# Scores of the prompt attention on 64 rows of the array instead of 128

## The chip, the cores and the metric

The kernel runs on one core of one Trainium2 chip. The metric is the device time of one execution in microseconds (us), the median of several runs. TensorE is called PE below (its weight loads PEld), VectorE DVE, ScalarE ACT, GpSimd POOL, and the queue that issues the transfers SP.

## What is computed

The reference is one inference step of a small decoder: one state-space layer (with its scan), then one attention layer, for a prompt of 1024 tokens and for 8 sequences of 8 new tokens each. The change touches only the prompt's attention. Its core in the reference is:

```python
DILATION_GROUPS = ((128, 1), (512, 4), (2048, 16))
...
    for gi in range(N_DGROUPS):
        window, dil = DILATION_GROUPS[gi]
        k, v = kv_groups[gi]
        n_keys = window // dil + 1
        idx = rows_groups[gi][:, None] - dil * jnp.arange(n_keys, dtype=jnp.int32)[None, :]
...
        s = jnp.einsum('bqkrd,bqjkd->bqkrj', qg, kg).astype(jnp.float32)
        s = jnp.where(valid[None, :, None, None, :], s, -jnp.inf)
        lse = jax.nn.logsumexp(s, axis=-1)
        pr = jnp.exp(s - lse[..., None])
        o = jnp.einsum('bqkrj,bqjkd->bqkrd', pr.astype(vg.dtype), vg)
```

There are 16 heads of 64 elements, which share 4 key and value heads. The contraction of a score therefore runs over 64 elements.

## The kernel before, in words

The prompt's attention is part of section 4. It is cut into 24 units: three dilation groups, times eight blocks of 128 queries. In a unit the 16 heads are taken two at a time, in 8 steps. Eleven units look at two blocks of 128 keys (`kind` is FULL, 256 columns of keys), thirteen at one block (OWN, 128 columns). Section 4 goes on with the attention of the new tokens ("sample"), which shares no tile of the change.

A step works on two heads, x = 0 and x = 1, whose 64 elements lie in rows 0 to 63 and 64 to 127 of the turned tiles. For step `st0`, TensorE does in order:

- the scores of step `st0` (L1236): for each of the two heads one matmul, with the turned queries `qT` as weights and the turned keys `kT` streamed. Both tiles have 128 rows. `qT` holds two copies of each pair of heads; in copy x the other head's 64 rows are zero, so that a contraction over all 128 rows gives head x alone. The two matmuls write two banks.
- the transposes of the exponentials of step `st0 - 2` (L1201), 2 or 4 of them;
- the products with the values of step `st0 - 3` (L1218), 2 or 4 of them;
- in steps 1, 3 and 5, transposes for the next unit: 2 for the keys (L1188), then twice 4 for the queries (L1192).

Every operand is f32. Such a matmul is two weight loads and two passes in the profile, so that 384 score matmuls show as 768 records; a transpose is one of each.

The other engines follow. DVE adds the mask and takes the maximum, once a head (L1136), negates it (L1140), and copies the turned exponentials of step `st0 - 2` out of bank 6 (L1120). There is one such bank: the next transposes wait for that copy. ACT takes the exponential, once a head (L1067), and copies what was turned for the next unit: the keys (L1032), and twice the queries (L1036). For the queries that is two copies each time, of 64 rows by 512 columns. POOL copies a block of keys (L1007). At the start of section 4 POOL also writes zeros into `qT` (L997, twice) and into `qz` (L999), the tile of the new tokens' queries.

SP issues in order, for each unit, the loads of queries, keys and values, the stores of an earlier unit, and in four units the loads of the new tokens' queries (L930, behind a wait for the zeros of `qz`); in the last two units it loads the caches of the first sequences.

Of the kernel before, what the change touches and what calls it, by code (L numbers as in the profile page):

```python
# [25 lines left out]
P = 128  # L26
# [26 lines left out]
AH, KVH, REP = 16, 4, 4  # L53
# [77 lines left out]
def trunk_kernel(nc, a, o, s):  # L131

    outer = ExitStack()
    with outer:
# [9 lines left out]
        bank = outer.enter_context(nc.psum_tensor("bank", [P, 8, 512], F32))  # L144
# [8 lines left out]
        h = keep("h", [P, NT, D])  # L153
# [24 lines left out]
        sb = sb_in(s1)  # L178
# [105 lines left out]
        def alone(eng):  # L284


            eng.sem_inc(q["waits_passed"], 1)
# [78 lines left out]
        sb = sb_in(sout)  # L366
# [90 lines left out]
        sb = sb_in(s2)  # L457
# [118 lines left out]
        sb = sb_in(s3)  # L576
# [240 lines left out]
        sb = sb_in(s4)  # L817
        HP = AH // 2
# [2 lines left out]
        kn = sb("kn", [P, 2, KVH * HD])  # L821
        vv = sb("vv", [P, 2, 2, KVH * HD])
        kT = sb("kT", [P, 2, KVH // 2, 2, P])
        qT = sb("qT", [P, 2, HP, 2, P])
        win = sb("win", [P, 2 * P])
        pair = sb("pair", [P, P])
        sc = sb("sc", [P, 4, 512])
        pT4 = sb("pT4", [P, 2, 512])
        mxs = sb("mxs", [P, 2, 2 * AH])
# [75 lines left out]
        def section4_sync(sp):  # L905
# [16 lines left out]

            def load_queries(kv):

                sp.wait_ge(f4["zeroed"], 3)
                for x in range(kv * REP, (kv + 1) * REP):
                    for g in range(NGR):
                        at = (x // (2 * REP) * 2 * REP + x % REP * 2 + kv % 2) * HD
                        src = s["q"][SEQ:TOK, g, at:at + HD].rearrange("(s t) d -> t s d", t=DSEQ)
                        sp.dma_start(qz[x * DSEQ:(x + 1) * DSEQ, :, g, kv // 2, (kv % 2) * HD:(kv % 2 + 1) * HD], src).then_inc(f4["qz_landed"], 16)  # L930
# [61 lines left out]

        def section4_gpsimd(pool):
            meet(pool, 4)
            for x in range(2):
                other = slice(64 * (1 - x), 64 * (1 - x) + 64)
                pool.memset(qT[other, :, :, x, :], 0.0).then_inc(f4["zeroed"], 1)  # L997
                pool.wait_ge(f4["zeroed"], x + 1)
            pool.memset(qz, 0.0).then_inc(f4["zeroed"], 1)  # L999

            def body(i, un, kind, before, nth):
                if un < UN - 1:
                    nx = un + 1
                    pool.wait_ge(f4["tr_ready"], turn_of(i, 6, 3 * un + 1))
                    pool.wait_ge(f4["s_full"], turn_of(i, 32, 16 * un))
                    alone(pool)
                    pool.tensor_copy(kT[:, nx % 2, :, 0, :], kT[:, un % 2, :, 1, :]).then_inc(f4["kp_ready"], 1)  # L1007

            units4(pool, body)
            pool.wait_ge(f4["qz_landed"], 16 * AH * NGR)  # L1010
            pool.wait_ge(f4["t_full"], HP * UN)

            def pick(i, d):

                if d > 1 or i is not None:
                    pool.wait_ge(f4["ktr_full"], turn_of(i, 14, 7 * max(0, d - 1)))
                alone(pool)
                pool.tensor_copy(qzs[:, d % 2, :, :, :], qz[:, bass.ds(turn_of(i, 2, d), 1), :, :, :].rearrange("p s g a d -> p (s g) a d")).then_inc(f4["qzs_ready"], 1)

            sequences(pool, pick)  # L1020

        def section4_scalar(act):
            meet(act, 4)

            def take(i, un, part):

                sl = un % 2
                act.wait_ge(f4["tr_full"], turn_of(i, 6, 3 * un + part + 1))
                if part == 0:
                    if un:  # L1030
                        act.wait_ge(f4["kp_ready"], turn_of(i, 2, un - 1))
                    act.copy(kT[:, sl, :, 1, :], bank[:, 7, 0:2 * P].rearrange("p (h n) -> p h n", h=2)).then_inc(f4["tr_ready"], 1)  # L1032
                else:
                    for x in range(2):
                        hs_ = slice(64 * x, 64 * x + 64)
                        last = act.copy(qT[hs_, sl, 4 * (part - 1):4 * part, x, :], bank[hs_, 7, :].rearrange("p (h n) -> p h n", h=4))  # L1036
                    last.then_inc(f4["tr_ready"], 1)

            def hand_out(i, un, part):

                sl = un % 2
                act.wait_ge(f4["pv_done"], turn_of(i, 16, 8 * un + 4 * (part + 1)))
                if un > 1 and part == 0:
                    act.wait_ge(ub_stored[sl], turn_of(i, 64, 64 * (un // 2)))
                act.copy(ub[:, sl, part * 512:(part + 1) * 512], bank[:, 4 + part, :]).then_inc(f4["u_taken"], 1)

            act.wait_ge(f4["zeroed"], 2)
            for part in range(3):
                take(None, 0, part)

            def body(i, un, kind, before, nth):
                sl = un % 2
                n = kind * P
                for j in range(HP):
                    st0 = HP * un + j
                    if j in (2, 4, 6) and un < UN - 1:
                        take(i, un + 1, j // 2 - 1)
                    if j == 3 and un:
                        hand_out(i, un - 1, 1)
                    if j == 7:  # L1060
                        hand_out(i, un, 0)
                    act.wait_ge(f4["masked"], turn_of(i, 16, st0 + 1))
                    if j == 0 and un > 1:
                        act.wait_ge(ub_stored[sl], turn_of(i, 64, 64 * (un // 2)))
                    for x in range(2):
                        v = sc[:, st0 % 4, 256 * x:256 * x + n]
                        last = act.activation(v, v, ACT.Exp, bias=nmx[:, sl, head(j, x):head(j, x) + 1],  # L1067
                                              accum_out=mxs[:, sl, AH + head(j, x):AH + head(j, x) + 1])
                    last.then_inc(f4["p_ready"], 1)

            units4(act, body)
            hand_out(None, UN - 1, 1)


            def turned(i, d, k):
                act.wait_ge(f4["ktr_full"], turn_of(i, 14, 7 * d + k + 1))
                b = bank[:, 6 + (7 * d + k) % 2, :]
                if k < 5:
                    kTs_copy(act, k, b)
                elif k == 5:  # L1080
                    act.copy(qTs[:, 0:2, :, :].rearrange("p g a n -> p (g a) n"), b.rearrange("p (x n) -> p x n", x=4)).then_inc(f4["ktr_ready"], 1)
                else:
                    act.copy(qTs[:, 2, :, :], b[:, 0:2 * P].rearrange("p (x n) -> p x n", x=2)).then_inc(f4["ktr_ready"], 1)

            def kTs_copy(act, k, b):
                if k < 4:

                    at = P + NEW + 2 * k * P
                    act.copy(kTs[:, :, at:at + 2 * P], b.rearrange("p (a n) -> p a n", a=2)).then_inc(f4["ktr_ready"], 1)
                else:  # L1090
                    act.copy(kTs[:, :, 0:P + NEW], b.rearrange("p (a n) -> p a n", a=2)[:, :, 0:P + NEW]).then_inc(f4["ktr_ready"], 1)

            for k in range(7):
                turned(None, 0, k)

            def sample(i, d):
                act.wait_ge(f4["ss_masked"], turn_of(i, 2, d + 1))
                act.activation(ssc[:, :], ssc[:, :], ACT.Exp, bias=st4[:, 4:5], accum_out=st4[:, 5:6]).then_inc(f4["se_ready"], 1)
                if d < NSEQ - 1:
                    for k in range(7):  # L1100
                        turned(i, d + 1, k)
                act.wait_ge(f4["rd_ready"], turn_of(i, 2, d + 1))
                act.wait_ge(f4["so_full"], turn_of(i, 2, d + 1))
                act.wait_ge(f4["os_stored"], turn_of(i, 32 * AH, 16 * AH * d))
                for kv in range(KVH):
                    ps = slice(32 * kv, 32 * kv + 32)
                    last = act.activation(osb[ps, d % 2, :], bank[ps, 0, kv * HD:(kv + 1) * HD], ACT.Copy, scale=st4[ps, 6:7])
                last.then_inc(f4["so_ready"], 1)

            sequences(act, sample)  # L1110
# [66 lines left out]
        def section4_tensor(pe):  # L1177
# [48 lines left out]
            def body(i, un, kind, before, nth):  # L1226
                sl, n = un % 2, kind * P
# [3 lines left out]
                for j in range(HP):  # L1231
                    st0 = HP * un + j
                    if st0 > 1:
                        pe.wait_ge(f4["masked"], turn_of(i, 16, st0 - 1))
                    for x in range(2):
                        pe.matmul(bank[:, 2 * (st0 % 2) + x, 0:n], qT[:, sl, j, x, :],  # L1236
                                  kT[:, sl, j // REP, 2 - kind:2, :].rearrange("p a n -> p (a n)"), start=True, stop=True).then_inc(f4["s_full"], 1)
                    if st0 > 1:
                        turn_scores(i, st0 - 2, kind if j > 1 else before)
                    if st0 > 2:  # L1240
# [76 lines left out]
        sb = sb_in(s5)  # L1317
# [784 lines left out]
```

## Time and profile before

| | |
|---|---|
| time, 3 runs | 3067.69, 3072.85, 3075.02 us (median 3072.85) |
| profiled execution | span 3063.7 us from first to last instruction; no time of its own is given beside it |
| TensorE busy | 2584.1 us (84% of the span), mean granted clock 0.918 |
| prompt attention | from about 2107 us (first scores) to about 2500 us of the span |

The span leaves out what lies before the first and after the last instruction; the median of the runs is 9.15 us above it and the lowest run 4.0 us. In a timeline, a row is a run of like instructions on one engine: its start, the time from the first one's start to the last one's end, the line, the operation, what is written and read, the shape (for a matmul, rows and columns of the array first, then the streamed tile) and the count. The time of a single matmul record contains its latency, so the pace of TensorE is read from start to start.

### The profile page before, as it was taken

The page shows a single profiled execution, that of the slowest core. Times are in us where ns is not written, and L with a number is a line of the kernel's source. Part 1 is how long each engine was busy: PE and PEld are TensorE (multiplying, and loading weights), DVE is VectorE, ACT ScalarE, POOL GpSimd, SP SyncE. Part 2 cuts the span into 40 slices and gives each one's busy share as a digit, 9 for nine tenths or more (in the row PEclk, how much of TensorE's full clock was granted, in tenths as well). Part 3 has the DMA queues.
Part 4 walks back from the last instruction along what each step waited for, and adds up shares of the span by engine and source line. Part 5 has one row for each costly group of instructions (what it writes and reads, how often), then busy time and mean ns, then how long its engine had stood idle before and what let it go on. Part 6 is the DMA issues. An engine that isn't in the chain of part 4 may idle for free. (4 is left out here: it accounts for less than half of the span.)

```text
span 3063.7 us, 39009 instructions
## 1 busy us (share of the span) xinstructions
PE 2584.1 (84%) x12966; PEld 2094.8 (68%) x12966; DVE 1443.2 (47%) x3019; ACT 1013.6 (33%) x2082; POOL 387.2 (13%) x270
## 2 busy tenths in 40 slices
PE   4899899899899499688696999997989877758588
PEld 3876776776776377466585788886888765536466
DVE  3455465465455223321652677713666641157321
ACT  3244244244244212411321222214667752210310
POOL 0023023023023000000120233301000000011000
PEclk8899899899999799799797999998999988879799
DMA  3111211211211733300123122222333463332201
GB/s 96 59 39 42 77 40 38 82 45 42 82 38 36 242 96 96 104 0 15 70 98 115 60 74 99 74 76 77 77 80 91 97 172 103 90 128 103 90 1 58
DMA packets 213958, 237.69 MB, mean 78 GB/s; under 512 B 25255, under 2 KB 155167, under 8 KB 212792
## 3 DMA queue, kind: packets, MB, share of 16 engines
q1 hardware_dynamic: 213816, 235.82, 25.4%
q8 instruction: 86, 1.41, 0.2%
q14 instruction: 56, 0.46, 0.1%
HBM read 174.88 MB, written 64.69 MB: 78 GB/s over the span
## 5 line engine op out<-in xcount | busy, mean ns | idle before, releaser
L696 PE MATMUL bank<-wh,uH 128*128 128x512 f32 x792 | 310.5, 392 | 11.1 <-DVE wl L628 8.9
L697 PE MATMUL bank<-wl,uH 128*128 128x512 f32 x792 | 310.1, 392 | 0.0
L698 PE MATMUL bank<-wh,uL 128*128 128x512 f32 x792 | 309.9, 391 | 0.0
L1934 PE MATMUL bank<-uH,wxh 128*128 128x364 f32 (+1 forms) x576 | 193.3, 336 | 14.9 <-issue 10.0
L1067 ACT ACTIVATE sc<-sc,nmx 128x128 f32<-128x128 f32 (+1 forms) x384 | 169.7, 443 | 103.3 <-DVE nmx L1140 102.2
L1936 PE MATMUL bank<-uH,wxl 128*128 128x364 f32 (+1 forms) x576 | 192.1, 334 | 5.4 <-issue 5.4
L1935 PE MATMUL bank<-uL,wxh 128*128 128x364 f32 (+1 forms) x576 | 192.5, 334 | 0.0
L696 PEld LDWEIGHTS bank<-wh,uH 128*128 128x128 f32 x792 | 150.0, 189 | 42.7 <-issue 11.4
L349 PE MATMUL bank<-cst,u 128*128 128x128 f32 (+1 forms) x360 | 74.6, 382 | 115.7 <-DVE u L327 112.3
L698 PEld LDWEIGHTS bank<-wh,uL 128*128 128x128 f32 x792 | 149.9, 189 | 31.4
L697 PEld LDWEIGHTS bank<-wl,uH 128*128 128x128 f32 x792 | 149.9, 189 | 31.1
L1236 PE MATMUL bank<-kT,qT 128*128 128x128 f32 (+1 forms) x768 | 165.1, 339 | 1.3 <-ACT qT L1036 1.3
L566 PE MATMUL bank<-wgh,uH 128*128 x288 | 125.3, 435 | 30.5 <-DVE square L535 18.0
L349 PEld LDWEIGHTS bank<-cst,u 128*128 128x128 f32 (+1 forms) x360 | 61.4, 205 | 129.4 <-DVE u L327 80.1
L1218 PE MATMUL bank<-vv,pT 128*128 128x64 f32 x1120 | 148.6, 269 | 0.1
L750 POOL TENSOR_TENSOR hs<-hs,mhalf 128x8 f32<-128x8 f32 (+1 forms) x54 | 108.5, 2009 | 287.2 <-DVE hs L782 287.2
L1218 PEld LDWEIGHTS bank<-vv,pT 128*128 128x128 f32 x1120 | 142.4, 194 | 0.5 <-DVE pT L1120 0.3
L1136 DVE CUSTOM_DVE_ANT_0 sc<-bank,win 128x256 f32<-128x256 f32 (+1 forms) x256 | 88.0, 381 | 104.6 <-PE bank L1236 92.1
L535 DVE TENSOR_TENSOR square<-square,bank 128x512 f32<-128x512 f32 (+1 forms) x36 | 24.7, 686 | 226.9 <-ACT square L517 226.9
L1948 PE MATMUL bank<-wzh,uH 128*128 128x512 f32 x288 | 126.0, 438 | 6.2 <-ACT raw L1696 6.2
L1934 PEld LDWEIGHTS bank<-uH,wxh 128*128 128x128 f32 x576 | 111.0, 193 | 21.5 <-issue 16.5
L1236 PEld LDWEIGHTS bank<-kT,qT 128*128 128x128 f32 x768 | 118.8, 198 | 6.6 <-ACT qT L1036 1.7
(289 smaller groups left out, 5715.2 us busy)
## 6 DMA issues: line engine op xcount, KB each, us to landing
yin<-scratch_yT SPq DMA_DIRECT2D x18, 1024.0 KB, 5.7
wr<-in_a_in_w SPq DMA_DIRECT2D x8, 2048.0 KB, 9.6
wx<-in_m_in_w SPq DMA_DIRECT2D x26, 512.0 KB, 3.8
scratch_q<-u SPq DMA_DIRECT2D x48, 256.0 KB, 2.0
qn<-scratch_q SPq DMA_DIRECT2D x48, 256.0 KB, 3.5
scratch_u<-ub SPq DMA_DIRECT2D x48, 256.0 KB, 2.9
u<-scratch_u SPq DMA_DIRECT2D x24, 512.0 KB, 5.0
h<-in_x_prompt SPq DMA_DIRECT2D x2, 4096.0 KB, 19.6
```

The source lines that it names most:

```text
L349: last = pe.transpose(bank[:, 2 * (t % 2) + f // 4, (f % 4) * P:(f % 4) * P + r], u[0:r, t % 2, f * P:(f + 1) * P], ident[0:r, 0:r])
L566: pe.matmul(gate_bank, uH[:, kk, cs], whigh, start=(kk == 0), stop=False)
L696: pe.matmul(bank[:, 4 + t % 3, :], high, whigh, start=(k == 0), stop=False)
L697: pe.matmul(bank[:, 4 + t % 3, :], high, wlow, start=False, stop=False)
L698: last = pe.matmul(bank[:, 4 + t % 3, :], low, whigh, start=False, stop=(k == KT - 1))
L1067: last = act.activation(v, v, ACT.Exp, bias=nmx[:, sl, head(j, x):head(j, x) + 1], accum_out=mxs[:, sl, AH + head(j, x):AH + head(j, x) + 1])
L1218: last = pe.matmul(bank[:, 4 + hd // 8, (hd % 8) * HD:(hd % 8 + 1) * HD], pT4[:, st0 % 2, (x * kind + k) * P:(x * kind + k + 1) * P], vv[: ...
L1236: pe.matmul(bank[:, 2 * (st0 % 2) + x, 0:n], qT[:, sl, j, x, :], kT[:, sl, j // REP, 2 - kind:2, :].rearrange("p a n -> p (a n)"), start=T ...
L1934: pe.matmul(to, wxh[:, f % 2, k, :], uH[:, k, c0:c1], start=(k == 0), stop=False)
L1935: pe.matmul(to, wxh[:, f % 2, k, :], uL1[:, k, c0:c1], start=False, stop=False)
L1936: last = pe.matmul(to, wxl[:, f % 2, k, :], uH[:, k, c0:c1], start=False, stop=(k == KT - 1))
L1948: pe.matmul(bank[:, 4, :], uH[:, k, ts], wzh[:, k, :], start=(k == 0), stop=False)
```

## The change

Each score matmul takes only the 64 rows of its own head, as weights and as streamed keys. The zero halves have no use then, and `qT` holds one copy of the turned queries instead of two. The two copies of ACT become one copy of all 128 rows. The zeroing of `qT` goes, and with it the waits for it. An unused tile `gap4` keeps the other tiles at their addresses.

```diff
-        qT = sb("qT", [P, 2, HP, 2, P])
+        qT = sb("qT", [P, 2, HP, P])
...
+        sb("gap4", [P, 2 * HP * P])
...
-                sp.wait_ge(f4["zeroed"], 3)
+                sp.wait_ge(f4["zeroed"], 1)
...
-            for x in range(2):
-                other = slice(64 * (1 - x), 64 * (1 - x) + 64)
-                pool.memset(qT[other, :, :, x, :], 0.0).then_inc(f4["zeroed"], 1)
-                pool.wait_ge(f4["zeroed"], x + 1)
             pool.memset(qz, 0.0).then_inc(f4["zeroed"], 1)
...
-                    for x in range(2):
-                        hs_ = slice(64 * x, 64 * x + 64)
-                        last = act.copy(qT[hs_, sl, 4 * (part - 1):4 * part, x, :], bank[hs_, 7, :].rearrange("p (h n) -> p h n", h=4))
-                    last.then_inc(f4["tr_ready"], 1)
+                    act.copy(qT[:, sl, 4 * (part - 1):4 * part, :], bank[:, 7, :].rearrange("p (h n) -> p h n", h=4)).then_inc(f4["tr_ready"], 1)
...
-            act.wait_ge(f4["zeroed"], 2)
...
                     for x in range(2):
-                        pe.matmul(bank[:, 2 * (st0 % 2) + x, 0:n], qT[:, sl, j, x, :],
-                                  kT[:, sl, j // REP, 2 - kind:2, :].rearrange("p a n -> p (a n)"), start=True, stop=True).then_inc(f4["s_full"], 1)
+                        rows = slice(64 * x, 64 * x + 64)
+                        pe.matmul(bank[:, 2 * (st0 % 2) + x, 0:n], qT[rows, sl, j, :],
+                                  kT[rows, sl, j // REP, 2 - kind:2, :].rearrange("p a n -> p (a n)"), start=True, stop=True).then_inc(f4["s_full"], 1)
```

## Rows read from the trace of the kernel before

**Rows 1.** The page, part 1: busy time of each engine.

```profile
PE 2584.1 (84%) x12966; PEld 2094.8 (68%) x12966; DVE 1443.2 (47%) x3019; ACT 1013.6 (33%) x2082; POOL 387.2 (13%) x270
```

**Rows 2.** Stretches: us, then each engine's busy us (instructions); clock, DMA.

```profile
2160.00:2210.00 50.00, 49.99 (x371) 45.20 (x371) 34.78 (x129) 32.85 (x104) 0.80 (x2) 1.00 0.34 83
...
2410.00:2460.00 50.00, 42.31 (x353) 39.33 (x351) 33.43 (x187) 40.30 (x152) 1.60 (x4) 1.00 0.44 105
```

**Rows 3.** Groups by shape: count, busy us, mean ns; idle before.

```profile
L1218 PE MATMUL bank<-vv,pT 128*128 128x64 f32 x1120 | 148.6, 269 | 0.1
...
L1236 PE MATMUL bank<-kT,qT 128*128 128x256 f32 x352 | 94.4, 391 | 0.0
...
L1236 PE MATMUL bank<-kT,qT 128*128 128x128 f32 x416 | 70.8, 296 | 1.3 <-ACT qT L1036 1.3
...
L1036 ACT COPY qT<-bank 64x512 f32<-64x512 f32 x96 | 55.4, 577 | 3.8 <-PE bank L1192 2.4
```

**Rows 4.** Timeline of TensorE, units that see two blocks: start, us.

```profile
2179.80 1.03 PE L1236 MATMUL bank<-kT,qT 128*128 128x256 f32 x4
...
2180.67 0.60 PE L1201 MATMUL bank<-cst,sc 128*128 128x128 f32 x4
...
2181.11 1.00 PE L1218 MATMUL bank<-vv,pT 128*128 128x64 f32 x8
...
2181.95 1.08 PE L1236 MATMUL bank<-kT,qT 128*128 128x256 f32 x4
```

**Rows 5.** Timeline, units that see one block.

```profile
2451.15 0.41 PE L1201 MATMUL bank<-cst,sc 128*128 128x128 f32 x2 [0.40 <-DVE pT L1120]
...
2454.36 0.41 PE L1201 MATMUL bank<-cst,sc 128*128 128x128 f32 x2 [0.40 <-DVE pT L1120]
...
2455.00 0.66 PE L1236 MATMUL bank<-kT,qT 128*128 128x128 f32 x4
...
2455.50 0.38 PE L1201 MATMUL bank<-cst,sc 128*128 128x128 f32 x2
...
2455.89 0.29 DVE L1136 CUSTOM_DVE_ANT_0 sc<-bank,pair 128x128 f32<-128x128 f32 x1 [0.56 <-PE bank L1201]
...
2456.61 0.42 DVE L1120 COPY pT<-bank 128x256 f32<-128x256 f32 x1
...
2457.18 0.41 PE L1201 MATMUL bank<-cst,sc 128*128 128x128 f32 x2 [0.40 <-DVE pT L1120]
```

**Rows 6.** Timeline of TensorE, sample attention, around 24-row matmuls.

```profile
2524.66 0.60 PE L1309 MATMUL bank<-ck,pTs 128*128 128x256 f32 x2
2525.18 0.69 PE L1309 MATMUL bank<-nk,pTs 24*128 24x256 f32 x2
2525.81 0.70 PE L1309 MATMUL bank<-ck,pTs 128*128 128x256 f32 x2
```

**Rows 7.** Timeline of TensorE, scan, from 64-row to 128-row matmuls.

```profile
302.33 0.72 PE L2026 MATMUL bank<-u,xdtd 64*128 64x128 f32 x5
302.98 0.66 PE L2017 MATMUL bank<-cst,raw 128*128 128x128 f32 x4
303.57 1.07 PE L2032 MATMUL bank<-h0T,u 128*64 128x512 f32 x2
```

**Rows 8.** What TensorE waited for, 2107 to 2500: total us, times, longest.

```profile
PE bank L1188 <- DMA kn<-scratch_kv: 21.4, 6, 8.0
PE bank L1201 <- DVE pT L1120: 16.6, 49, 0.9
```

**Rows 9.** Timeline, before the first scores.

```profile
2103.62 1.17 ACT L1036 COPY qT<-bank 64x512 f32<-64x512 f32 x2 [1.21 <-PE bank L1192]
...
2104.84 1.11 PE L1192 MATMUL bank<-cst,qn 128*128 128x128 f32 x4 [1.26 <-ACT qT L1036]
```

**Rows 10.** Stretches of the scan with 64-row matmuls; clock last but two.

```profile
295.00:300.00 5.00, 5.00 (x28) 2.92 (x28) 2.76 (x4) 1.17 (x2) 0.00 (x0) 1.00 0.38 105
...
312.00:320.00 8.00, 7.08 (x31) 4.56 (x30) 3.15 (x5) 0.00 (x0) 0.00 (x0) 0.50 0.17 47
```

## The prediction, written before the changed kernel was run

> **What bounds the kernel now.** I read the page first: TensorE is busy 84% of the span [rows 1], so a change of its work can show. The change touches only the prompt's attention, so I cut that stage into stretches. In the units that see two key blocks TensorE is busy 49.99 us of 50; in those that see one block 42.31 of 50, with ACT at 40.30 and DVE at 33.43 [rows 2]. These are two different limits, and I price them apart.
>
> The units with two blocks (11 units, 88 steps; 352 score passes of 256 columns) run at TensorE's pace: four score passes take 2180.67 - 2179.80 = 0.87 us, four transposes 0.44, eight value passes 0.84, together 2.15 us a step [rows 3, 4]. A pass of 256 columns is therefore 0.217 us, which is the stream itself (about 0.213); the weights load beneath it. The value passes have 64 columns (a stream of 0.053) but come every 0.105 to 0.111: there the weight load sets the pace, and so it does in the score passes of 128 columns, where load and stream are both about 0.11.
>
> The units with one block (13 units, 104 steps; 416 passes of 128 columns) are a loop over engines. Two steps take 2457.18 - 2454.36 = 2.82 us, and 2454.36 - 2451.15 = 3.21 where query transposes for the next unit lie in between [rows 5]. The loop: transposes (2454.36), values, scores (2455.00), mask on DVE (2455.89), copy out of bank 6 (2456.61), next transposes (2457.18). Of every two score groups one is in the loop; the other runs while DVE works, and TensorE then idles 0.40 us. In this stage TensorE waited 16.6 us in 49 such places for that copy, and 21.4 us in 6 places for keys from memory [rows 8].
>
> **The change, part by part.** *The switch of rows.* After the change every step goes from 128-row work to 64-row work and back, which it never did before. The trace has this elsewhere. In the sample attention two passes of 256 columns start at 2524.66 and stream to 2525.09; the next ones, on 24 rows, load their weights at 2525.18: 0.09 later, and not beneath the stream. Their stream ends 0.107 + 2 x 0.213 later, at 2525.71, and the next 128-row weights load at 2525.81 [rows 6]. The scan shows the same with 64 rows: five passes from 302.33 at 0.111 end at 302.89, the 128-row transposes begin their load at 302.98 [rows 7]. So a switch costs a drain of 0.093 us, and the load of the new weights is bare: 0.107 for an f32 operand, 0.055 for a transpose (in [rows 7] 0.055 + 4 x 0.109 + 0.093 = 0.58 of the 0.59 between 302.98 and 303.57).
>
> A rule of the Trainium skill stands beside this: in "TensorEngine Tiling (Array Packing)", section "Key Properties", a change of tiling mode, as against a change of tile, drains TensorE. The trace agrees, with 0.09 us each time.
>
> In a step:
> - into the scores, after values: the last value pass (0.053), the drain (0.093), the load (0.107) = 0.253 to the first score stream, where it is 0.111 now: +0.142. After transposes (steps 2, 4, 6): 0.109 + 0.093 + 0.107 = 0.309 where it is 0.109: +0.200.
> - out of the scores: drain 0.093 and transpose load 0.055: +0.148.
> - round trip: 0.290 in five steps of eight, 0.348 in three; mean 0.312 us.
>
> *What two halves of the array give back.* The two heads now use different rows and write different banks, so their passes may run side by side. No row shows this. The bounds are nothing, and head 1 wholly beneath head 0, which is 2 x 0.213 = 0.427 us with 256 columns. In all rows passes start in program order and, on one set of rows, a stream apart. The order is head 0 first pass, head 0 second, head 1 first, head 1 second; head 1's first can start with head 0's second at best, and its second must follow its first. That hides one pass of four: 0.213. I take this middle value. With 128 columns the loads keep their pace of 0.107, nothing is hidden, and I take 0 (at most 0.213, if the loads of the two halves too go side by side).
>
> Two blocks: 88 x (0.312 - 0.213) = +8.7 us. Bounds: 88 x 0.312 = +27.5 with no overlap, 88 x (0.312 - 0.427) = -10.1 with all.
>
> One block: the score group in the loop comes after transposes in three of four pairs of steps. For such a pair TensorE's added work is 0.290 + 0.348 = 0.638, less its idle 0.40 = 0.24, which is more than the 0.200 in the loop. In the fourth pair 0.580 - 0.40 = 0.18 against 0.142. A unit: 3 x 0.24 + 0.18 = 0.90 us; 13 units: +11.7 us. Bounds: 0 if loads also overlap, and 13 x 8 x 0.312 = +32 if the idle time hides nothing.
>
> *ACT's copies.* 96 copies of 0.577 us become 48: 27.7 us less ACT time [rows 3]. A copy of 128 rows by 512 columns should take as long as one of 64, since the columns are the same. With two blocks ACT isn't in TensorE's way: nothing. With one block a late exponential delays transposes that mostly wait for DVE's copy anyway [rows 8]: -1 us, bounds 0 and 13 x 2 x 0.58 = -15. Before the first scores both pairs are bare, TensorE waiting each time for ACT (1.26 us in [rows 9]): 2 x 0.58 = -1.2 us.
>
> *POOL's zeros.* The two memsets of `qT` and ACT's wait go. They lie beneath the first loads: the first copy of turned queries is at 2103.62 [rows 9], behind the keys' landing and turning. Nothing; if the loads came sooner the 3.65 us of POOL would count. SP's wait for `qz` ends sooner, and no load stands there by then: nothing.
>
> *Waits for memory.* Six waits for keys take 21.4 us, the longest 8.0 [rows 8]. Their loads are issued some five steps ahead, and steps that get longer between issue and need are paid out of the wait: three long waits x about 6 steps x 0.1, and a little in the short ones: -3 us (bounds -1, -6).
>
> Sum: 8.7 + 11.7 - 1 - 1.2 - 3 = +15.2 us, against a span of 3063.7: 3078.9. The median of the runs lies 9.15 us above the span, so I forecast 3072.85 + 15.2 = 3088.
>
> **The rivals.**
> - *No overlap of the heads.* Nothing in the trace shows two streams at once. Two blocks cost 27.5 instead of 8.7: +34, 3107 us.
> - *A balance.* If the loads of the two halves overlap as well, the one-block units cost about 1 instead of 11.7; +4.5, 3077 us, which can't be told from no change.
> - *Faster.* Head 1's two passes both run beneath head 0's. A step's scores then take half their time; it decides in favour once more than 0.312 us a two-block step is hidden. Two blocks -10.1, one block about 0, copies -2.2, memory waits 0: about -12, 3060 us. Against it stands the order of starts in every row. The Trainium skill has this in "TensorEngine Tiling (Array Packing)", section "Theoretical Speedup": up to 2x where one small dimension is at most 64. No run here shows that.
> - *The clock.* After waits the scan's 64-row stretch ran at a granted clock of 0.50 (1.2 GHz) from 312 to 320, while a busy one from 295 to 300 kept 1.00 (2.4 GHz) [rows 10]. If the one-block units fell to half, about 10 us of TensorE work in each would double and some 100 us be lost: 3170. The stretch at 1.00, on 64 rows, speaks against it.
>
> **How the numbers follow.** Forecast case (overlap of one pass) 0.47; no overlap 0.20; balance 0.16; faster 0.12; clock 0.05. What a measurement of this kernel can tell from no change is 0.3%, 9.2 us. The forecast case reaches from +5 to +26 (the one-block term between 5 and 20), so that some 0.08 of its 0.47 falls within 9.2 us. Slower: 0.39 + 0.20 + 0.05 = 0.64. Same: 0.08, of the balance 0.12, of the faster case 0.02 = 0.22. Faster: 0.14. The range leaves out the clock case and the outer halves of the no-overlap and faster cases: 3064 to 3110.
>
> **What would show it.** In the changed trace: score passes as 64*128; their first weight load about 0.09 us after the last value stream ends, and the transposes' load 0.09 after the last score stream. With overlap, the four score starts of a two-block step lie at 0, 0.21, about 0.21 and 0.43 after the first; without, 0.21 apart throughout. A two-block step of about 2.25 us with overlap, 2.46 without. Two one-block steps about 3.0 us instead of 2.82. 48 copies of about 0.58 us. The forecast is wrong if the switch between these modes costs less here than in the scan, if head 1 starts together with head 0, or if the clock in this stage falls.

## The result and the profile after

The changed kernel takes 3100.36 us (median of 4 runs, 3098.0 to 3105.16) against 3073.93 before. The ratio is 1.0094, with a 95% interval from 1.0068 to 1.012: slower by 26 us, inside the range of the forecast and 12 us above its middle. The profiled execution took 3098.0 us; its span is 3096.2 us, at a mean granted clock of 0.895 where it was 0.918.

Part 1 of the page of the changed kernel: TensorE (PE) is busy 52 us longer than before [rows 1], ACT 29 us less.

```profile
PE 2636.2 (85%) x12966; PEld 2102.5 (68%) x12966; DVE 1445.6 (47%) x3019; ACT 984.9 (32%) x2034; POOL 383.8 (12%) x268
```

L1236 of before is L1230 now, L1036 is L1031, L1201 is L1194, L1218 is L1211, L1192 is L1185, L1007 is L1004. POOL's copy of a block of keys comes once a unit, when the last scores of the unit before it are done, and so it marks the start of each unit. Its rows in the changed kernel, for units 1, 4, 5, 17, 18, 21 and 22:

```profile
2125.77 0.40 POOL L1004 COPY kT<-kT 128x256 f32<-128x256 f32 x1 [16.95 <-PE bank L1230]
...
2177.96 0.40 POOL L1004 COPY kT<-kT 128x256 f32<-128x256 f32 x1 [17.56 <-PE bank L1230]
2195.97 0.40 POOL L1004 COPY kT<-kT 128x256 f32<-128x256 f32 x1 [17.60 <-PE bank L1230]
...
2395.20 0.40 POOL L1004 COPY kT<-kT 128x256 f32<-128x256 f32 x1 [13.22 <-PE bank L1230]
2416.97 0.40 POOL L1004 COPY kT<-kT 128x256 f32<-128x256 f32 x1 [21.38 <-PE bank L1230]
...
2473.70 0.40 POOL L1004 COPY kT<-kT 128x256 f32<-128x256 f32 x1 [18.50 <-PE bank L1230]
2492.58 0.40 POOL L1004 COPY kT<-kT 128x256 f32<-128x256 f32 x1 [18.49 <-PE bank L1230]
```

The same rows of the kernel before, for units 1, 17 and 22, and then all score matmuls of both kernels with their first and last start:

```profile
2118.73 0.40 POOL L1007 COPY kT<-kT 128x256 f32<-128x256 f32 x1 [15.72 <-PE bank L1236]
...
2396.96 0.40 POOL L1007 COPY kT<-kT 128x256 f32<-128x256 f32 x1 [12.91 <-PE bank L1236]
...
2466.40 0.40 POOL L1007 COPY kT<-kT 128x256 f32<-128x256 f32 x1 [11.87 <-PE bank L1236]
...
L1236 PE MATMUL bank<-kT,qT x768: 275/376/635, 2107.2 to 2498.5; 128*128 128x128 f32 x104, 128*128 128x256 f32 x88
...
L1230 PE MATMUL bank<-kT,qT x768: 272/417/793, 2111.9 to 2530.0; 64*128 64x128 f32 x104, 64*128 64x256 f32 x88
```

That cuts the stage in four:

| stretch | before, us | after, us | difference |
|---|---|---|---|
| first scores to unit 1 (unit 0, one block) | 11.5 | 13.9 | +2.4 |
| unit 1 to unit 17 (all two-block units, five of one block) | 278.2 | 269.4 | -8.8 |
| unit 17 to unit 22 (five units of one block) | 69.4 | 97.4 | +27.9 |
| unit 22 to the last scores (two units of one block) | 32.1 | 37.4 | +5.3 |
| stage | 391.3 | 418.1 | +26.8 |

Unit by unit, the eleven two-block units take 10.0 us less together, and the five one-block units between them 0.2 to 0.3 us more each. So the change won where the forecast had it lose, and lost in the last third of the stage. The rest of the span is 6 us longer: the first scores start 4.7 us later, and what follows the last ones takes 1.0 us more. No run shows where most of that comes from.

Where it won: TensorE's timeline in a two-block unit, and its weight loads at the second group of scores.

```profile
2184.88 1.00 PE L1211 MATMUL bank<-vv,pT 128*128 128x64 f32 x8
2185.81 0.70 PE L1230 MATMUL bank<-kT,qT 64*128 64x256 f32 x4
2186.53 0.63 PE L1194 MATMUL bank<-cst,sc 128*128 128x128 f32 x4
2187.00 1.00 PE L1211 MATMUL bank<-vv,pT 128*128 128x64 f32 x8
2187.84 0.61 PE L1185 MATMUL bank<-cst,qn 128*128 128x128 f32 x4
2188.38 0.70 PE L1230 MATMUL bank<-kT,qT 64*128 64x256 f32 x4
2189.01 0.66 PE L1194 MATMUL bank<-cst,sc 128*128 128x128 f32 x4
...
2188.37 0.30 PEld L1230 LDWEIGHTS bank<-kT,qT 64*128 64x128 f32 x4 [0.17 <-issue]
```

A group of scores takes 2189.01 - 2188.38 = 0.63 us from its first weight load to the next group's, where it was 0.87 [rows 4]. That is one bare load of 0.107, two streams of 0.213 and a drain of 0.093: four passes in the time of two. The four weight loads are done within 0.30 us; one after the other, 0.107 apart and 0.18 long, they would take 0.50, so they overlap too. A narrow window shows which passes run together. It covers the first 0.23 us of the group and holds two passes:

```profile
2188.38 0.49 PE L1230 MATMUL bank<-kT,qT 64*128 64x256 f32 x2
```

They start 0.007 us apart, the next two 0.320 later (the bare load, which the first records include, and a stream). It is the first pass of both heads, then the second of both: in the trace only the last two records raise the semaphore that each matmul raises at its end.

Where it lost: stretches of the changed kernel. The columns are us, then busy us and instructions of PE, PEld, DVE, ACT and POOL, then the granted clock, the DMA share and GB/s.

```profile
2160.00:2210.00 50.00, 49.47 (x388) 39.44 (x386) 36.89 (x136) 30.09 (x104) 1.21 (x3) 1.00 0.30 74
2401.00:2537.00 136.00, 131.63 (x625) 108.72 (x625) 58.73 (x326) 64.42 (x250) 3.62 (x7) 0.50 0.39 96
```

In unit 17 TensorE waits 4.4 us for unit 18's keys, until 2403.2 us. (The expectations below call them unit 17's; they are turned one unit ahead of their use.) In this wait, at 2401 us, the granted clock falls to 0.50 (1.2 GHz), and it stays there for 136 us, to the end of the prompt attention, while TensorE is busy 131.6 us of it. In the kernel before the clock fell at the same wait and came back to 1.00 (2.4 GHz) after 6.8 us:

```profile
2403.00:2410.00 7.00, 5.09 (x25) 5.10 (x26) 2.04 (x12) 2.17 (x9) 0.00 (x0) 0.53 0.16 49
2410.00:2471.00 61.00, 51.20 (x427) 47.59 (x425) 40.92 (x228) 50.01 (x188) 2.00 (x5) 1.00 0.51 127
```

At half the clock a one-block step is no longer a loop over engines; TensorE alone sets it. TensorE in the changed kernel, without idle time in any row:

```profile
2427.74 0.80 PE L1230 MATMUL bank<-kT,qT 64*128 64x128 f32 x4
2428.47 0.69 PE L1194 MATMUL bank<-cst,sc 128*128 128x128 f32 x2
2428.96 0.96 PE L1211 MATMUL bank<-vv,pT 128*128 128x64 f32 x4
2429.84 0.80 PE L1230 MATMUL bank<-kT,qT 64*128 64x128 f32 x4
2430.57 0.69 PE L1194 MATMUL bank<-cst,sc 128*128 128x128 f32 x2
```

A step takes 2430.57 - 2428.47 = 2.10 us, where two took 2.82 [rows 5], and a unit 18.9 us instead of 12.3 to 13.3.

The waits of TensorE in the stage, for [rows 8]: the waits for DVE's copy shrank from 16.6 us to 8.1. Those for keys show as 28.2, but the longest of them, 12.8 us, is the one before the first scores, which the window of [rows 8] leaves out (11.8 us in the kernel before). Without it the six waits for keys fell from 21.4 us to 15.4.

```profile
PE bank L1181 <- DMA kn<-scratch_kv: 28.2, 7, 12.8
PE bank L1194 <- DVE pT L1113: 8.1, 26, 0.5
```

ACT's copies of the turned queries, for [rows 3]: one copy of 128 rows takes 573 ns, as one of 64 rows did (577).

```profile
L1031 ACT COPY qT<-bank 128x512 f32<-128x512 f32 x48 | 27.5, 573 | 7.6 <-PE bank L1185 7.5
```

### The profile page after: what moved, and what is told of

Same layout as the page of the kernel before. It is cut to its first block and busy times, and to the rows that moved or that the text cites. A ratio compares the mean times of both kernels' runs of the same rounds, so it can differ in the third digit from the quotient of the medians.

```text
span 3096.2 us, 38959 instructions
## 1 busy us (share of the span) xinstructions
PE 2636.2 (85%) x12966; PEld 2102.5 (68%) x12966; DVE 1445.6 (47%) x3019; ACT 984.9 (32%) x2034; POOL 383.8 (12%) x268
## 5 line engine op out<-in xcount | busy, mean ns | idle before, releaser
L1211 PE MATMUL bank<-vv,pT 128*128 128x64 f32 x1120 | 170.6, 295 | 0.0
L1211 PEld LDWEIGHTS bank<-vv,pT 128*128 128x128 f32 x1120 | 167.8, 223 | 0.0
L566 PE MATMUL bank<-wgh,uH 128*128 x288 | 127.5, 443 | 30.4 <-DVE square L535 18.0
L1230 PE MATMUL bank<-kT,qT 64*128 64x128 f32 (+1 forms) x768 | 132.2, 429 | 0.7 <-ACT qT L1031 0.7
L1194 PE MATMUL bank<-cst,sc 128*128 128x128 f32 x560 | 117.2, 322 | 9.6 <-DVE pT L1113 8.1
```

Source lines behind the costliest of these rows:

```text
L566: pe.matmul(gate_bank, uH[:, kk, cs], whigh, start=(kk == 0), stop=False)
L1211: last = pe.matmul(bank[:, 4 + hd // 8, (hd % 8) * HD:(hd % 8 + 1) * HD], pT4[:, st0 % 2, (x * kind + k) * P:(x * kind + k + 1) * P], vv[: ...
L1230: pe.matmul(bank[:, 2 * (st0 % 2) + x, 0:n], qT[rows, sl, j, :], kT[rows, sl, j // REP, 2 - kind:2, :].rearrange("p a n -> p (a n)"), star ...
```

## The experiments

Two theories stood against each other. Clock: the two-block units gain, and all of the loss is that TensorE's clock doesn't come back in one-block units with 64-row scores. Switch: drains and bare loads cost more than the heads give back. Runs of one kernel spread by 20 us and more in some series (the kernel before from 3051.9 to 3086.2), so ratios with their intervals and the units in the traces are read together.

### 64-row scores in the two-block units alone

```diff
-                        pe.matmul(bank[:, 2 * (st0 % 2) + x, 0:n], qT[:, sl, j, x, :],
-                                  kT[:, sl, j // REP, 2 - kind:2, :]...
+                        rows = slice(64 * x, 64 * x + 64) if kind == FULL else slice(0, P)
+                        pe.matmul(bank[:, 2 * (st0 % 2) + x, 0:n], qT[rows, sl, j, x, :],
+                                  kT[rows, sl, j // REP, 2 - kind:2, :]...
```

(on the kernel before, which keeps its zero halves and both copies)

> The kernel before, with 64-row scores in the eleven two-block units alone; the one-block units keep 128 rows, zero halves and both copies. Clock theory (the changed kernel loses its time only because TensorE's granted clock stays at 0.50 in the last one-block units): the two-block units take 17.85 us instead of 18.7, 11 x 0.85 = 9 us less than before, about 3065, and the stretch behind 2401 us comes back to 1.00 as in the kernel before. Switch theory (drains and bare weight loads, as the prediction summed them, cost more than the two heads give back): 9 to 27 us more than before, 3082 to 3101.

Measured: 3065.76 us, ratio 0.998 (0.9953 to 1.0007). The stage takes 383.4 us instead of 391.3. Two-block units, and the stretch behind the wait:

```profile
2172.73 0.40 POOL L1007 COPY kT<-kT 128x256 f32<-128x256 f32 x1 [17.55 <-PE bank L1237]
2190.73 0.40 POOL L1007 COPY kT<-kT 128x256 f32<-128x256 f32 x1 [17.60 <-PE bank L1237]
2208.57 0.40 POOL L1007 COPY kT<-kT 128x256 f32<-128x256 f32 x1 [17.44 <-PE bank L1237]
...
2404.00:2465.00 61.00, 51.44 (x429) 47.82 (x427) 41.04 (x229) 50.35 (x189) 2.00 (x5) 1.00 0.52 129
```

The units are those of the changed kernel (18.0 and 17.84 us), and the clock is back at 1.00. The switch theory wanted at least +9 us.

### 64-row scores in the one-block units alone

The same edit with `kind == OWN`.

> The kernel before, with 64-row scores in the thirteen one-block units alone. Clock theory: the granted clock falls to 0.50 in the wait near 2403 us and stays there to the end of the prompt attention, as in the changed kernel: about 26 + 9 = 35 us more than before, 3109. Switch theory: the one-block term of the prediction alone, +12 us, 3086, at a granted clock that returns to 1.00.

Measured: 3110.1 us, ratio 1.0127 (1.0071 to 1.0183): +37 us, as the clock theory has it. The stretches:

```profile
2414.00:2465.00 51.00, 49.44 (x235) 40.33 (x236) 21.56 (x120) 27.81 (x100) 0.81 (x2) 0.50 0.33 80
2466.00:2496.00 30.00, 25.38 (x210) 20.51 (x210) 21.05 (x115) 24.71 (x95) 1.21 (x3) 1.00 0.50 131
2496.00:2540.00 44.00, 37.15 (x176) 31.32 (x177) 15.20 (x86) 18.27 (x68) 1.60 (x2) 0.50 0.46 110
```

One detail was not expected: at 2466 us the clock did come back, in the midst of one-block units, and held for 30 us until the next wait for keys. Such units were seen at either level.

### The single copy alone

```diff
-                        rows = slice(64 * x, 64 * x + 64)
+                        rows = slice(0, P)
```

(on the changed kernel)

> The changed kernel, but each score matmul takes all 128 rows of the single copy of the turned queries, so the scores of both heads of a pair are summed (the separation of the heads is left out). What is left of the change is the single ACT copy and the missing zeros. Prediction's term: 2 us less than before, 3071, spans of one-block units as before (12.3 and 13.9 us). Rival, ACT sets the pace in one-block units: up to 15 us less, 3058. Clock: back to 1.00 behind the wait near 2403 us in both.

Measured: 3075.49 us in one run, the stage 391.3 us as before. One-block units take 12.78 and 12.27 us (POOL's copies at 2448.15, 2460.93 and 2473.20), and the clock returned 6.8 us after the wait. Halving ACT's copies, 28 us of its time, is worth nothing in the stage: ACT was not in the way.

### Both heads on one half of the rows

```diff
-                        rows = slice(64 * x, 64 * x + 64)
+                        rows = slice(0, 64)
```

(on the changed kernel)

> The changed kernel, but both heads of a pair take rows 0 to 63, so head 1's scores are replaced by head 0's. The switches of rows stay, the overlap of the heads can't be. If the overlap is what the changed kernel gains in the two-block units: score passes a stream apart, a step about 2.15 + 0.35 = 2.5 us, a unit about 21 us instead of 17.85, 30 us and more above the changed kernel. If passes on one set of rows overlap just as well: as the changed kernel. Clock: if it is the halved rows that keep it down, it stays at 0.50 in the last one-block units here too; if it is the shorter time that overlapped scores take, it comes back to 1.00.

Measured: 3386.47 us in one run, far above what any theory gave. The clock stood at 0.50 from 2089.5 us for 737 us, through two-block and one-block units alike:

```profile
2160.00:2826.00 666.00, 665.94 (x2493) 543.82 (x2493) 234.98 (x1058) 228.97 (x815) 9.60 (x22) 0.50 0.22 53
...
2300.19 2.07 PE L1230 MATMUL bank<-kT,qT 64*128 64x256 f32 x4
2302.20 1.11 PE L1194 MATMUL bank<-cst,sc 128*128 128x128 f32 x4
```

TensorE has no idle time in 666 us and still isn't granted full clock. The second block settles the overlap: on one half of the rows the group takes 2302.20 - 2300.19 = 2.01 us at half clock. On two halves, at half clock too, it takes 2275.81 - 2274.66 = 1.15 in the changed kernel:

```profile
2274.66 1.22 PE L1230 MATMUL bank<-kT,qT 64*128 64x256 f32 x4
2275.81 1.12 PE L1194 MATMUL bank<-cst,sc 128*128 128x128 f32 x4
```

On one half the four passes run one after the other, 0.43 us apart, so it is the two halves of the array that let two run at once. The step was expected at 2.5 us; at half clock it takes 39.3 / 8 = 4.9. The one-block units take 22.3 us here and 18.9 in the changed kernel, both at 0.50: with 128 columns the two halves hide something as well.

### The changed kernel without the wait near 2403 us

```diff
-                if un in EARLY:
-                    load_queries(EARLY.index(un))
+                for kv in {1: (0, 1), 8: (2,), 9: (3,)}.get(un, ()):
+                    load_queries(kv)
```

> The changed kernel, with the loads of the new tokens' queries issued in units 1, 8 and 9 instead of 8, 9, 16 and 17, so that nothing stands ahead of unit 17's keys and the 4.4 us wait near 2403 us goes. If the clock falls because TensorE waits and then can't come back (wait theory): full clock until the wait for unit 23's keys, units 16 to 21 at 12.3 to 14 us instead of 18.4 to 22.9, 30 us and more less than the changed kernel, about 3066. If 64-row scores in one-block units pull the clock down by themselves (load theory): it falls to 0.50 somewhere in units 16 to 19 all the same, and the time stays near 3096.

Measured: 3076.19 us, ratio to the kernel before 1.0011 (0.9983 to 1.0039), with runs from 3055.45 to 3098.09. Both theories hold in part. The wait was gone and the clock stayed at 1.00; units 17 to 19 are 11.87 and 12.81 us apart by POOL's copies. Then it fell at 2434 us and stayed down for 95 us. No wait of TensorE over 1 us is near, but one of 0.7 us for keys ended 1.5 us before:

```profile
2380.00:2434.00 54.00, 48.73 (x402) 40.10 (x402) 36.56 (x190) 37.21 (x148) 1.61 (x4) 1.00 0.41 100
2434.00:2529.00 95.00, 92.94 (x442) 77.03 (x440) 41.18 (x228) 46.20 (x177) 2.81 (x5) 0.50 0.44 109
```

So the long wait is not needed: such units can lose the clock behind a short one, or without any. (The kernel before with the same loads waited 1.0 us for keys, until 2423.7, and kept its clock.) Only this run has a trace, but the mean granted clock of every run is on record: 0.910 to 0.914 in the three fastest (3055 to 3064 us), 0.895 in the two slowest (3089 and 3098), 0.912 to 0.919 in the kernel before. The spread fits a fall that comes at a different time in each run, or not at all.

### Some 128-row work done twice

```diff
-                for x in range(2):
+                for x in list(range(2)) * times:
...
-                        turn_scores(i, st0 - 2, kind if j > 1 else before)
+                        turn_scores(i, st0 - 2, kind if j > 1 else before, times=2 if un in (16, 17) and j > 1 else 1)
...
-                            values(i, un, j - 3, kind, nth)
+                            values(i, un, j - 3, kind, nth, times=2 if un in (16, 17) else 1)
```

(on the changed kernel; the first change in the transposes and in the values). The wait for unit 18's keys lies in unit 17, so unit 16 is doubled ahead of it and six steps of unit 17 behind it.

> The changed kernel, but in unit 17 and in unit 16 behind its wait the transposes of the exponentials and the products with the values are done twice (the same data, on 128 rows). If the clock comes back once TensorE has a stretch that is mostly 128-row work: 0.50 ends within these units, some 10 us after 2403 us, the rest of the one-block units takes 12.3 us each, about 22 us less than the changed kernel, 3078. If it doesn't: 14 steps x about 1.3 us at half clock more, 3118.

Measured: 3075.5 us in one run, 25 us below the changed kernel's median, with more work. The clock:

```profile
2403.00:2410.00 7.00, 7.00 (x38) 6.10 (x36) 2.80 (x17) 2.86 (x11) 0.00 (x0) 0.53 0.45 98
2410.00:2471.00 61.00, 52.92 (x440) 43.49 (x439) 40.75 (x223) 42.19 (x174) 2.02 (x5) 1.00 0.47 118
2471.00:2516.00 45.00, 37.80 (x179) 31.85 (x180) 15.20 (x86) 17.48 (x66) 1.60 (x2) 0.51 0.47 112
```

It was back 6.8 us after its fall and held through units 18 to 21, where nothing is doubled. It fell again at the wait for unit 23's keys, behind which nothing is doubled either, and stayed down. This is plain evidence for the clock: work was added, and the time fell. It is one run, though, and its wait for unit 18's keys was shorter, 2.0 us instead of 4.4. A short wait alone doesn't bring the clock back, as the version above shows, but that the return came from the doubled work is not beyond chance.

### Two switches a step, the scores on 128 rows

```diff
+                    pe.matmul(bank[:, 2 * (st0 % 2), 0:8], qT[0:64, sl, j, 0, :], kT[0:64, sl, j // REP, 1, 0:8], start=True, stop=True)
                     for x in range(2):
```

(on the kernel before)

> The kernel before, with one more matmul ahead of the scores of each step, on rows 0 to 63 and 8 columns, overwritten by the scores. The scores stay on 128 rows; what is added is the pair of switches. Switch-idle theory (the drains and bare loads of each step keep the clock down, not the halved rows): the clock stays at 0.50 over most of the stage as with both heads on one half, a two-block unit takes about 38 us, 3380 in all. Rows theory (it is the scores on half the rows): the clock rises as in the kernel before, a two-block step takes 0.5 to 0.6 us more (two switches, two loads, two short passes), a unit about 23 us, 3120 to 3145 in all.

Measured: 3192.99 us in one run, between the two. The clock came to 1.00 in the two-block units, though only after 54.6 us at 0.50 (20.5 in the kernel before), which take in the whole of unit 0 and 17 us of unit 1, and a unit took 22.3 us there; behind the wait near 2467 us it stayed at 0.50 for 78 us, and again from 2575 for 55:

```profile
2190.00:2240.00 50.00, 50.00 (x347) 44.97 (x346) 29.20 (x107) 28.24 (x89) 0.81 (x2) 1.00 0.28 67
2469.00:2547.00 78.00, 78.00 (x334) 72.60 (x334) 27.91 (x156) 33.85 (x125) 1.21 (x3) 0.50 0.23 54
```

So the switches alone can hold the clock down in one-block units, with every score on all rows. In two-block units they didn't hold it: there it took score passes on half the rows, one after the other. Each is one run, so that both count is likely and not shown. What 64-row scores would do without switches wasn't tried.

### The early loads alone, and the two-block version again

> The kernel before with only the earlier loads of the new tokens' queries. If the 4.3 us wait for unit 17's keys is all that they remove: 4 us less than before, and with the recovery of the clock behind it (6.8 us at half) perhaps 3 more; ratio 0.998 to 0.9985. If the gain of the version with two-block scores and early loads (ratio 0.995) comes from the loads: 0.995.

Measured: 3063.29 us, ratio 0.9985 (0.9968 to 1.0002). The stage is 383.6 us, the wait for unit 18's keys and the fall of the clock with it are gone.

> The version with 64-row scores in the two-block units alone, again, with more rounds. From its units (17.85 us against 18.7, eleven of them): 9 us less than before, ratio 0.997, where three rounds gave 0.998 with an interval that reaches 1.0007.

Measured: 3068.98 us, ratio 0.9997 (0.9983 to 1.0011), less than expected. The units are right; the stage is 387.3 us. The difference to the first trace of this version (383.4) is at the wait near 2264 us, whose unit takes 30.4 us by POOL's copies, where it took 26.92 in that trace and 25.67 in the kernel before:

```profile
2257.17 0.40 POOL L1007 COPY kT<-kT 128x256 f32<-128x256 f32 x1 [12.91 <-PE bank L1237]
2287.57 0.40 POOL L1007 COPY kT<-kT 128x256 f32<-128x256 f32 x1 [29.99 <-PE bank L1237]
...
2264.00:2284.00 20.00, 16.08 (x68) 12.58 (x69) 6.22 (x24) 6.37 (x20) 0.00 (x0) 0.50 0.37 94
```

The clock was at 0.50 for 20.5 us there, against 6.8 in the kernel before. In the four traces of versions with 64-row scores in the two-block units alone it took 13.7, 20.5, 30.7 and 13.7 us to come back from this wait, and 6.8 in all three with 128-row scores (the kernel before, the single copy, the early loads). So part of the 9 us is given back here, a different part in each run. The changed kernel itself took 6.8 in its trace and up to 20.5 in the experiments on it, so the size stays open. In neither series is the two-block version alone told from the kernel before.

### A version that beats both kernels

The two-block scores and the early loads together, twice:

> 64-row scores in the two-block units alone, and the same earlier loads. Both theories: clock as before, two-block units at 17.85 us, the wait of 4.3 us gone: 9 + 4 = 13 us less than the kernel before, 3060. Rival: the earlier loads delay the keys of unit 2 or of unit 9, and 3 to 5 us come back there: 3065.

> 64-row scores in the two-block units and the earlier loads, again, as the candidate for a version that beats both kernels: 9 + 4 to 7 us less than before, ratio 0.995 to 0.996 with an interval below 0.998. Rival: the first result was chance, ratio 0.997 like the version without the loads.

Measured: 3054.75 us, ratio 0.9951 (0.9934 to 0.9968), and again 3056.93 us, ratio 0.996 (0.9942 to 0.9978). It is faster than the kernel before by 0.4 to 0.5%, 13 to 17 us. The stage of the second trace is 377.3 us, 14 less than before and 6.3 less than with the early loads alone. The medians of that series are 3069.6 us (before), 3063.3 (loads alone), 3069.0 (two-block scores alone) and 3056.9 (both); that both beat the loads alone is likely by them, but the intervals of the two ratios overlap. The profiled run of the first series was its slowest, 3077.21 us; the clock stood at 0.50 for 30.7 us behind the wait near 2275 us.

Then with the load of unit 9 moved on to unit 17, so that unit 10's keys come in time (`{1: (0, 1), 8: (2,), 17: (3,)}`):

> 64-row scores in the two-block units, and the loads of the new tokens' queries in units 1, 8 and 17, so that neither unit 17's keys (4.3 us) nor unit 10's (6.7 us) have them in front. If the two-block scores lose a part of their gain because the clock comes back late behind the wait near 2273 us (0.50 for 13.7 to 30.7 us with them, 6.8 without): no stretch at 0.50 there, the unit that takes 27 to 35 us now takes 18 to 19, and the time is 12 to 16 us below the version with the loads in units 1, 8 and 9, ratio 0.991 to 0.992 to the kernel before. If only the wait itself is won: 5 us, ratio 0.994.

Measured: 3057.36 us, ratio 0.9958 (0.9933 to 0.9984). In the trace the step holds: the clock is 1.00 throughout, and the unit takes 17.58 us.

```profile
2264.58 0.40 POOL L1007 COPY kT<-kT 128x256 f32<-128x256 f32 x1 [12.91 <-PE bank L1237]
2282.16 0.40 POOL L1007 COPY kT<-kT 128x256 f32<-128x256 f32 x1 [17.19 <-PE bank L1237]
...
2121.00:2394.00 273.00, 258.32 (x2041) 213.62 (x2040) 192.25 (x808) 196.75 (x657) 6.81 (x17) 1.00 0.36 86
```

The stage is 374.1 us, only 3 less than with the loads in unit 9, since the wait for unit 18's keys is back, with its fall of the clock. The 12 to 16 us that were expected did not come: by the ratios the two can't be told apart.

## Why the prediction was right, and where not

**The total** came out within its range by luck, for a reason that it gave a chance of 0.05. The two-block units were priced 19 us too high, and the clock, which the sum put at nothing, cost 33.

**The switch of rows** was sized well. The drain of 0.093 and the bare load of 0.107 appear as written: out of the scores 0.63 = 0.107 + 2 x 0.213 + 0.093. Into them, from the start of the value passes, it is 0.93 us where it was 0.84 (2185.81 - 2184.88), and the new load is bare. The four transposes behind the scores take 0.49 instead of 0.44. Together a step gets 0.09 - 0.24 + 0.05 = 0.10 us shorter: 0.33 spent (0.29 was forecast) against 0.427 hidden.

**What two halves of the array give back** is the step that failed first: "head 1's first can start with head 0's second at best". It starts with head 0's first. The step took the order of the instructions for the order of the passes, but an f32 matmul's second pass waits behind its own first pass, and head 1's first waits for neither. So 0.427 us a step is hidden, not 0.213. The two-block term was not +8.7: the eleven units took 10.0 us less. Its lower bound, -10.1, and the rival "faster" (0.312 - 0.427 = -0.115 a step) had it: a unit fell from 18.85 to 18.01 us, 0.105 a step.

**The one-block term**, +11.7, failed too, and by the same step: "the loads keep their pace of 0.107, nothing is hidden". The loads of the two halves go side by side here as well. In the changed kernel at full clock four passes of 128 columns start 0, 0.007, 0.213 and 0.220 us after the first, and a group takes 0.42 to 0.45 us with its bare load and its drain, where it took 0.44 to 0.50. That is the term's other bound, 0. With the early loads, units 17 and 18 took 11.87 and 12.81 us in the changed kernel and 11.90 and 12.70 in the kernel before with the same loads, by POOL's copies; the one-block units that stand between two-block ones took 0.2 to 0.3 us more.

**The clock** was weighed as a rival and put aside because a scan stretch with 64-row matmuls had run at 1.00. That stretch was a poor witness: of the fourteen passes of its loop only eight were on 64 rows. The price was put at some 100 us over thirteen units, 7.7 each; it was 18.9 us for a unit instead of 12.3 to 13.3, but only from unit 17 on: 27.9 + 5.3 = +33 us. That the clock can stay down in one-block units with 64-row scores is shown by five kernels; the forecast's reason against it is refuted. The traces side by side show the same; the kernels with both heads on one half (0.50 throughout) and with two switches a step are left out. This is how long the clock stood at 0.50, in us:

| one-block scores | from before the first scores | at the wait for unit 18's keys | at the wait for unit 23's keys |
|---|---|---|---|
| 128 rows, eight traces | 20.5 in all | 6.8 in all five that have it | 10.2 in all |
| 64 rows, changed kernel | 27.3 | 136.5, to the end of the stage | |
| 64 rows, no other unit on 64 | 34.1 | 51.2 | 44.4 |
| 64 rows, changed with early loads | 44.4 | no such wait; 95.6 from 2434 us | |
| 64 rows, changed with work done twice | 37.5 | 6.8, behind it doubled work | 44.4 |

What holds it down in these units, the switches, the half of the rows or the two together, stays open.

**ACT's copies** (-1): 0, by the single-copy experiment. **The start** (-1.2) was right: before the first scores TensorE waits for ACT's copies 0.68 and 0.67 us, instead of twice 1.26. But the first unit ran 2.4 us longer, with the clock at 0.50 for 27.3 us from 2097.4 instead of 20.5 from 2092.8. **POOL's zeros**: no gain is to be seen, as said. **Waits for memory** (-3) came to -6.0, for another reason: those near 2273 and 2403 us kept their size (6.7 and 4.4 us, before 6.7 and 4.3); the one for unit 23's keys fell from 8.0 to 2.1, by the long units ahead of it at half clock. Where the clock was up, with the work done twice, it was 8.3.

## What to carry to other kernels

Price a change of TensorE's work twice, once in busy time and once in what it does to the granted clock: ask after each wait in the stage whether the work behind it will bring the clock back. Two matmuls on disjoint halves of the rows are worth having where their streams are long against a drain and a bare load (256 columns: 0.427 us hidden for 0.31 to 0.35 spent), and worth nothing with 128 columns inside a loop over engines. Where a kernel has both kinds of unit, change the one and leave the other; here that gained 9 us in the traced units and nothing that the medians show (0.998 and 0.9997), until the loads were moved as well (0.995 and 0.996).

## What the runs showed of the hardware that was not expected

- Two f32 matmuls on rows 0 to 63 and 64 to 127 start 0.007 us apart, weight loads included, and their first passes run together before either's second.
- TensorE's clock stayed at 0.50 for 737 us in which its records leave almost no idle time (665.94 us of 666), with scores on 64 rows one after the other and two switches a step.
- One-block units with 64-row scores ran at either level: 30 us at 1.00 and 51 and 44 us at 0.50 in one trace. Where the transposes and value products of a unit were done twice, it was back after 6.8 us, in one trace.
- Two switches a step around a matmul of 8 columns, with the scores on 128 rows, went with a clock at 0.50 for 78 us in one-block units, and at 1.00 in two-block units, in one trace.
